# Hybrid decoder trunk on one core: the up projection of feed-forward groups 1 to 3 as seven block products, with five shared weight buffers, and paired weighing in dilated attention

## The chip, the core and the metric

One core of a Trainium2 chip runs the whole kernel. The metric is device microseconds (us) of one launch. Engines: PE (TensorE, matmuls), DVE (VectorE), ACT (ScalarE), POOL (GpSimd) and SP (SyncE, which here issues DMAs). On chip, matmuls read SBUF and accumulate into PSUM. Each engine works through its own queue in order and waits on semaphores.

## What is computed

A decoder trunk of two layers on 512 tokens of width 1024, in float32. Each layer has a token mixer, cross-attention to 256 memory tokens and a feed-forward part; the change is in the last, and a little in the dilated attention of the mixer:

```
h = rms_norm(x, g[4])
f = jnp.square(jax.nn.relu(h @ w_up[l])) @ w_down[l]     # 1024 -> 4096 -> 1024
x = x + rms_norm(f, g[5])
```

In the dilated attention, six heads of width 64 weigh values with softmax probabilities, 128 queries at a time over the keys up to them.

## The kernel before

**Split numbers.** Every operand x of a large matmul is kept as a pair: `hi`, a copy rounded to the type float32r (ACT), and `lo = x - hi` (DVE, which subtracts two SBUF tiles). `three_passes` (L731) multiplies hi by hi, hi by lo and lo by hi, so each 128x128 block of a product takes three matmuls. Weights come in blocks of 512 rows by 512 columns (one 1 MB load by SP), are split into one of two slots of `w_hi` and `w_lo`, and PE may begin with block b when `w_lo` of b is written; ACT may write slot b again when PE has finished block b - 2.

**The feed-forward part of a layer** runs in four groups (g = 0 to 3) of 1024 hidden features.

- *Up projection*: four weight blocks; a block gives four tiles of 128 features by 512 tokens, four chunks deep, so 16 x 12 = 192 matmuls of 512 columns for a group (`up_jobs`, L1025; group 0 begins in `first_up`, L1005, with half tiles of 256 columns). ACT writes relu of each tile to `u` (`relu_up`, L1357), DVE squares it in place (`square_up`, L1509; one operand is PSUM, one SBUF).
- *Down projection*: seven block products in place of eight (the scheme of Strassen and Winograd). POOL makes four sums of weight blocks (L2089, L2094, L2098, L2112), each in two halves of 128x1024, and one difference of the hidden features, `a5` (L2104, two halves of 128x512); DVE makes the other three (`late_sum`, L1493). Each product (`product`, L1037) has 24 matmuls of 512 columns. For each one ACT and DVE split its weight block (`product_hi` L1155, `product_lo` L1479) and its rows (`rows_hi` L1169, `rows_lo` L1486), and DVE adds results from PSUM to `ys` (`add_product`, L1515).

The order is written out by hand. PE's is `PRODUCTS`: m1, m5, m6, m2, m7, m3, m4. Each of ACT, DVE and POOL has an `mlp_group` (L1363, L1882, L2065) that lists its work in its queue's order; `load_group` (L602) does so for SP. POOL's sums of a group run during the up projection of that group. Weight blocks of the up projection land in `w_raw` (2 buffers); those of the down projection in `w_raw`, `w_more` (3) and `w_hs`.

**Dilated attention.** In every second tile of the projections that run beside it, PE weighs one pair of heads (`a_weigh`, L801: 64-column matmuls into bank 3 of `work`), transposes probabilities and scores the next pair (`a_step`, L815).

Of the kernel before, what the change touches and what calls it, by code (L numbers as in the profile page):

```python
# [7 lines left out]
F32 = mybir.dt.float32  # L8
# [8 lines left out]
P = 128  # L17
# [50 lines left out]
PRODUCTS = ("m1", "m5", "m6", "m2", "m7", "m3", "m4")  # L68
ADD_ORDER = ("m1", "m6", "m7", "m3", "m4")
GROUP_BLOCKS = UP_BLOCKS + len(PRODUCTS)  # L70
BLOCKS = HEAD_BLOCKS + GROUPS * GROUP_BLOCKS
RAW_GROUP = UP_BLOCKS + 1
RAWS = HEAD_BLOCKS + GROUPS * RAW_GROUP
# [3 lines left out]
assert HEAD_BLOCKS % WSLOTS == 0 and BLOCKS % WSLOTS == 0 and RAWS % WSLOTS == 0 and GROUPS % 2 == 0 and WSLOTS == KB == 2 and FF == GROUPS * KB * BK * P  # L77


def group_block(g, i):  # L80

    return HEAD_BLOCKS + GROUP_BLOCKS * g + i


def product_block(g, name):

    return group_block(g, UP_BLOCKS + PRODUCTS.index(name))


def raw_at(b):  # L90

    if b < HEAD_BLOCKS:
        return b % WSLOTS, b // WSLOTS
    if b >= BLOCKS:
        return (b - BLOCKS) % WSLOTS, RAWS // WSLOTS
    g, i = divmod(b - HEAD_BLOCKS, GROUP_BLOCKS)
    if i == UP_BLOCKS + PRODUCTS.index("m2"):
        i = UP_BLOCKS + 1
    slot = (i + g) % WSLOTS
    earlier = sum(KB if slot == h % WSLOTS else KB + 1 for h in range(g))  # L100
    return slot, HEAD_BLOCKS // WSLOTS + earlier + i // WSLOTS


def add_number(g, name, i):

    return ADDS * g + 2 * ADD_ORDER.index(name) + i + 1

# [100 lines left out]
BLOCK_TILES = [j[5] for j in JOBS for _ in range(KB)] + GROUPS * ([4] * UP_BLOCKS + [2] * len(PRODUCTS))  # L208
# [33 lines left out]

def unit_step(b, t):
# [10 lines left out]
POOL_LINKS = 41  # L254

# [56 lines left out]
def trunk(nc, x, mem, positions, norm_g, w_in, sgu_w, sgu_b, sgu_ln_g, sgu_ln_b, w_out,  # L312
          x_wq, x_wkv, x_wo, w_up, w_down, c_ident, c_logcount, c_upper, c_decay, c_inv, out):
    weights = {"w_in": w_in, "w_out": w_out, "x_wq": x_wq, "x_wkv": x_wkv, "x_wo": x_wo}
    with ExitStack() as ctx:
# [6 lines left out]
        hT_hi = sb("hT_hi", [P, KC, S], F32R)  # L322
        hT_lo = sb("hT_lo", [P, KC, S], F32R)
        w_hi = sb("w_hi", [P, WSLOTS, BK, 512], F32R)
# [6 lines left out]
        ys = sb("ys", [P, T, D])  # L331
        gains = sb("gains", [P, 3, D])
# [62 lines left out]
        probsT = part("probsT", 44, [P, 2, S])  # L395
# [30 lines left out]
        w_hs = nc.alloc_sbuf_tensor_at("w_hs", [P, BK, 512], F32, offset=hs_start)  # L426
# [48 lines left out]
        q_loaded = [counted(f"q_loaded{i}", 16 * GROUPS) for i in range(4)]  # L475
        t_made = counted("t_made", 8 * GROUPS)
# [5 lines left out]
        relued = counted("relued", UP_TILES * GROUPS)  # L482
# [87 lines left out]
        def _(sp):  # L570
            def load_block(l, b, src):
                cols = src.shape[-1]
                if l is not PROLOGUE:

                    sp.wait_ge(w_lo_done, nth(w_lo_done, l, b - WSLOTS + 1))
                sp.dma_start(w_raw[:, b % WSLOTS, :, 0:cols],
                             src.rearrange("a (k p) c -> p (a k) c", p=P)).then_inc(w_loaded[b % WSLOTS], 16)
# [16 lines left out]
            def split_of(l, g, name):
                sp.wait_ge(w_lo_done, nth(w_lo_done, l, product_block(g, name) + 1))
# [1614 lines left out]
```

## Time and profile before

| | us |
|---|---|
| three runs | 1484.68, 1484.73, 1486.24 (median 1484.73) |
| the profiled execution: its own time | 1484.52 |
| its span, first to last instruction | 1482.4 |
| PE busy in the span | 1468.4 (99%) |
| DVE, ACT, POOL busy | 902.4 (61%), 634.2 (43%), 384.6 (26%) |
| one feed-forward group (1 to 3), start to start on PE | 81.6 |

The granted TensorE clock is a share of 2.4 GHz; its mean over the span is 0.998. An instruction's duration in a timeline runs from its start to its end, including time in which it is held up after it began; the starts of consecutive instructions of an engine are a little closer than the durations, since their beginnings overlap with the ends before them. Matmuls overlap much, so their cost is read from start to start.

### The profile page before, as it was taken

What the parts mean: (1) busy time and instruction counts of PE and PEld (TensorE: products, weight loads), DVE (VectorE), ACT (ScalarE), POOL (GpSimd) and SP (SyncE); (2) the same over time, 40 slices, a digit from 0 to 9 for tenths busy, and PEclk for the clock granted to TensorE, in tenths of its full rate; (3) what the DMA queues carried; (4) which work ended last, traced back from release to release, by engine and by line L of the source; (5) the groups of instructions that cost most, each with busy time, mean ns of one, the idle gap of its engine ahead of it and who ended that gap; (6) DMA issues with size and microseconds to landing.
All of it is one profiled execution on the core that took longest, in us unless ns stands there. A gap on an engine that the chain in (4) does not pass through costs nothing.

```text
span 1482.4 us, 19066 instructions
## 1 busy us (share of the span) xinstructions
PE 1468.4 (99%) x7810; PEld 1257.4 (85%) x7810; DVE 902.4 (61%) x1041; ACT 634.2 (43%) x877; POOL 384.6 (26%) x272
## 2 busy tenths in 40 slices
PE   9999999999999999999999999999999999999997
PEld 7978898889898888888898889988898988888886
DVE  6345554836467566574982465747466584757659
ACT  6335423534344343343653454325444342534344
POOL 2001720300162513315030028102002805151422
PEclk9999999999999999999999999999999999999999
DMA  8522132431324334242363233134203352423402
GB/s 288 178 93 93 46 141 85 149 108 57 114 86 142 113 109 147 61 167 100 114 195 118 64 99 123 58 114 170 86 29 114 115 169 86 141 86 119 137 29 100
DMA packets 83959, 168.39 MB, mean 114 GB/s; under 512 B 3745, under 2 KB 19873, under 8 KB 82849
## 3 DMA queue, kind: packets, MB, share of 16 engines
q1 hardware_dynamic: 82432, 164.90, 33.1%
q10 hardware_dynamic: 1440, 2.27, 0.4%
q8 instruction: 62, 1.02, 0.3%
q14 instruction: 25, 0.20, 0.0%
HBM read 160.87 MB, written 6.29 MB: 113 GB/s over the span
## 4 chain that ended last, share of the span: by engine, by line
PE 94%; DVE 3%; issue 1%; POOL 1%; ACT 1%; DMA 0%; POOLq 0%; DVEq 0%; SPq 0%; ACTq 0%
PE proj L733 26%; PE proj L735 26%; PE proj L734 26%; PE work L733 3%; PE work L735 3%; PE work L734 3%; PE work L762 2%; PE work L798 1%; PE work L809 1%; PE work L788 1%; PE work L889 1%; PE work L868 0%; DVE w_lo L1476 0%; DMA gains<-in_norm_g_dram 0%; PE work L924 0%
## 5 line engine op out<-in xcount | busy, mean ns | idle before, releaser
L1476 DVE TENSOR_TENSOR w_lo<-w_raw,w_hi 128x2048 fp32r<-128x2048 f32 (+1 forms) x103 | 235.6, 2288 | 252.9 <-ACT w_hi L1153 252.7
L733 PE MATMUL proj<-hT_hi,w_hi 128*128 128x512 f32 (+1 forms) x800 | 298.7, 373 | 0.0
L734 PE MATMUL proj<-hT_lo,w_hi 128*128 128x512 f32 (+1 forms) x800 | 297.7, 372 | 0.0
L735 PE MATMUL proj<-hT_hi,w_lo 128*128 128x512 f32 (+1 forms) x800 | 297.7, 372 | 0.0
L1153 ACT ACTIVATE w_hi<-w_raw 128x2048 fp32r<-128x2048 f32 (+1 forms) x103 | 185.2, 1798 | 234.6 <-PE proj L735 234.4
L733 PE MATMUL proj<-w_hi,hT_hi 128*128 128x512 f32 (+1 forms) x640 | 238.1, 372 | 1.1 <-DVE hT_lo L1662 1.1
L735 PE MATMUL proj<-w_hi,hT_lo 128*128 128x512 f32 (+1 forms) x640 | 232.2, 363 | 0.0
L734 PE MATMUL proj<-w_lo,hT_hi 128*128 128x512 f32 (+1 forms) x640 | 231.9, 362 | 0.0
L735 PEld LDWEIGHTS proj<-hT_hi,w_lo 128*128 128x128 f32 x800 | 150.7, 188 | 26.2
L733 PEld LDWEIGHTS proj<-hT_hi,w_hi 128*128 128x128 f32 x800 | 150.7, 188 | 26.1 <-DVE w_lo L1476 0.4
L734 PEld LDWEIGHTS proj<-hT_lo,w_hi 128*128 128x128 f32 x800 | 150.8, 188 | 26.0
L733 PEld LDWEIGHTS proj<-w_hi,hT_hi 128*128 128x128 f32 x640 | 120.6, 188 | 13.9 <-DVE hT_lo L1662 1.6
L735 PEld LDWEIGHTS proj<-w_hi,hT_lo 128*128 128x128 f32 x640 | 120.1, 188 | 12.9
L734 PEld LDWEIGHTS proj<-w_lo,hT_hi 128*128 128x128 f32 x640 | 120.4, 188 | 11.8
L733 PE MATMUL proj<-w_hi,a_hi 128*128 128x512 f32 x320 | 124.7, 390 | 0.0
L735 PE MATMUL proj<-w_hi,a_lo 128*128 128x512 f32 x320 | 124.5, 389 | 0.0
L734 PE MATMUL proj<-w_lo,a_hi 128*128 128x512 f32 x320 | 124.5, 389 | 0.0
L2089 POOL TENSOR_TENSOR w_more<-w_more 128x1024 f32<-128x1024 f32 x16 | 38.1, 2403 | 267.7 <-DVE w_lo L1476 258.8
L2055 POOL TENSOR_SCALAR half_mean<-half_sum 128x4 f32<-128x4 f32 x6 | 2.3, 379 | 322.5 <-ACT half_squares L1195 245.7
L1167 ACT ACTIVATE w_hi<-w_more 128x2048 fp32r<-128x2048 f32 x32 | 61.3, 1916 | 53.8 <-PE proj L735 53.8
L1361 ACT ACTIVATE u<-proj 128x512 f32<-128x512 f32 x64 | 38.1, 595 | 97.1 <-PE proj L735 97.1
L1483 DVE TENSOR_TENSOR w_lo<-w_more,w_hi 128x2048 fp32r<-128x2048 f32 x32 | 73.3, 2290 | 10.1 <-ACT w_hi L1167 10.1
(210 smaller groups left out, 2530.6 us busy)
## 6 DMA issues: line engine op xcount, KB each, us to landing
w_raw<-in_w_up_dram SPq DMA_DIRECT2D x32, 1024.0 KB, 5.7
w_more<-in_w_down_dram SPq DMA_DIRECT2D x24, 1024.0 KB, 5.1
w_raw<-in_w_in_dram SPq DMA_DIRECT2D x28, 768.0 KB, 4.5
w_raw<-in_x_wkv_dram SPq DMA_DIRECT2D x15, 1024.0 KB, 5.1
w_raw<-in_w_out_dram SPq DMA_DIRECT2D x8, 1024.0 KB, 5.1
w_raw<-in_x_wq_dram SPq DMA_DIRECT2D x8, 1024.0 KB, 5.1
w_raw<-in_x_wo_dram SPq DMA_DIRECT2D x8, 1024.0 KB, 5.1
w_hs<-in_w_down_dram SPq DMA_DIRECT2D x8, 1024.0 KB, 5.1
```

What stands on the lines that cost most here:

```text
L733: nc.tensor.matmul(dst, l_hi, r_hi, start=first, stop=False, skip_group_check=more)
L734: nc.tensor.matmul(dst, l_hi, r_lo, start=False, stop=False, skip_group_check=more)
L735: return nc.tensor.matmul(dst, l_lo, r_hi, start=False, stop=last, skip_group_check=more)
L762: mm = nc.tensor.transpose(work[:, 2 * (n % 2) + half, k * P:(k + 1) * P], src[:, c * P:(c + 1) * P], ident[:])
L788: mm = nc.tensor.matmul(work[:, head, 0:n], left[rows, p, q], right[rows, p, 0:n], start=i == 0, stop=i == len(passes) - 1)
L798: mm = nc.tensor.transpose(work[:, 2, j * P:(j + 1) * P], probs[:, u % 2, j * P:(j + 1) * P], ident[:])
L1153: nc.scalar.activation(w_hi[:, slot, :, 0:cols], w_raw[:, raw, :, 0:cols], ACT.Copy).then_inc(w_hi_done, 1)
L1167: nc.scalar.activation(w_hi[:, b % WSLOTS], blocks_of(g)[name], ACT.Copy).then_inc(w_hi_done, 1)
L1361: nc.scalar.activation(u[:, m], proj[:, m % 4], ACT.Relu).then_inc(relued, 1)
L1476: nc.vector.tensor_tensor(w_lo[:, slot, :, 0:cols], w_raw[:, raw, :, 0:cols], w_hi[:, slot, :, 0:cols].bitcast(F32), ALU.subtract).then_in ...
L1483: nc.vector.tensor_tensor(w_lo[:, b % WSLOTS], blocks_of(g)[name], w_hi[:, b % WSLOTS].bitcast(F32), ALU.subtract).then_inc(w_lo_done, 1)
L2089: nc.gpsimd.tensor_tensor(b22[:, k], b12[:, k], b22[:, k], ALU.add).then_inc(t_made, 1)
```

## The change

In groups 1 to 3 the up projection, too, becomes seven block products p1 to p7. The tokens are cut into two halves of 256, so that a product has 48 matmuls of 256 columns. Four combinations of quadrants of the input (t1 to t4) are made once in a layer by POOL (`quadrant_sums`, 11 operations of 128x1024) and split by ACT and DVE. Each up projection is a *phase* of its own, as is each down projection (seven phases in a layer): four loads into a ring of five buffers (`w_raw` and `w_more`), four weight sums on POOL in two halves each. Sums 1 to 4 serve products 7, 6, 5 and 3. The product order is 1, 2, 6, 5, 7, 3, 4 in both. Results of p1, p6 and p5 are copied to `u` by ACT, those of p2, p7 and p3 added there by DVE and squared from SBUF. Group 0's up projection stays as it was. In the dilated attention two pairs of heads are weighed in one step, every fourth tile, and `probsT` has two buffers. Its core:

```diff
-PRODUCTS = ("m1", "m5", "m6", "m2", "m7", "m3", "m4")
+PRODUCTS = ("m1", "m2", "m6", "m5", "m7", "m3", "m4")
+UPS = ("p1", "p2", "p6", "p5", "p7", "p3", "p4")
...
+OPERAND = {"1": "a", "2": "b", "6": "f", "5": "a", "7": "c", "3": "b", "4": "d"}
+SUMS = {"7": 1, "6": 2, "5": 3, "3": 4}
...
+WEIGH_SLOTS = 4
...
+def weighed_at(j):
+
+    return (j - 6, j - 4) if j >= 6 and j % 4 == 2 else ()
...
+            def load_phase(l, p):
+
+                split_of(l, p - 1, "6")
+                sums_made(l, p - 1, SUMS["3"])
+                load_quarter(l, p, "a")
+                split_of(l, p - 1, "5")
+                load_quarter(l, p, "c")
+                split_of(l, p - 1, "7")
+                load_quarter(l, p, "d")
+                split_of(l, p - 1, "3")
+                load_quarter(l, p, "b")
...
-                if j >= 4:
-                    a_weigh(l, j - 4)
                 if 2 <= j < UNITS + 2:
                     a_turn(l, j - 2)
+                if weighed_at(j):
+                    pe.wait_ge(a_out, nth(a_out, l, sum(weighed_by(t) < j for t in range(T))))
+                for u in weighed_at(j):
+                    a_weigh(l, u)
...
+            def up_product(l, g, name):
...
+                pe.wait_ge(w_lo_done, nth(w_lo_done, l, b + 1))
...
+                for i in range(2):
...
+                    for m in range(2 * i, 2 * i + 2):
+                        f = slice(m * P, (m + 1) * P)
+                        at = slice(m % 2 * (S // 2), (m % 2 + 1) * (S // 2))
+                        for k in range(BK):
+                            mm = three_passes(proj[:, (0 if on_x else 2) + i, at], w_hi[:, slot, k, f], w_lo[:, slot, k, f],
+                                              hi[:, k], lo[:, k], fresh and m % 2 == 0 and k == 0, k == BK - 1, more=True)
+                    mm.then_inc(tile_done, 1)
...
-                    if name == "m7" and g == GROUPS - 1 and l < DEPTH - 1:
-                        pe.wait_ge(gathered, nth(gathered, l, 4 if i == 0 else 6))
-                        turn_normed(l, "memk", i)
+                    if (name, i) in MEMORY_TURNS and g == GROUPS - 1 and l < DEPTH - 1:
+                        t = MEMORY_TURNS.index((name, i))
+                        pe.wait_ge(gathered, nth(gathered, l, 6))
+                        turn_normed(l, "memk", t)
```

ACT and DVE in an up projection of groups 1 to 3, and DVE in every down projection:

```diff
+            def later_up(l, g):
+                up_copy(l, g, "p1")
+                product_hi(l, g, "p6")
+                if g == 1:
+                    quadrant_split_hi(l, "t4")
+                product_hi(l, g, "p5")
+                up_copy(l, g, "p6")
+                product_hi(l, g, "p7")
+                rows_hi(l, g, "m1")
+                up_copy(l, g, "p5")
+                product_hi(l, g, "p3")
+                if g == GROUPS - 1 and l < DEPTH - 1:
+                    load_memory(l)
+                product_hi(l, g, "p4")
+                product_hi(l, g, "m1")
+                up_relu(l, g)
+                product_hi(l, g, "m2")
+                rows_hi(l, g, "m2")
...
+            def later_up(l, g):
+                product_lo(l, g, "p6")
+                up_add(l, g, "p2")
+                up_square(l, g, "p2")
+                if g == 1:
+                    quadrant_split_lo(l, "t4")
+                product_lo(l, g, "p5")
+                product_lo(l, g, "p7")
+                rows_lo(l, g, "m1")
+                product_lo(l, g, "p3")
+                up_add(l, g, "p7")
+                up_square(l, g, "p7")
+                product_lo(l, g, "p4")
...
+                up_add(l, g, "p3")
+                up_square(l, g, "p3")
+                product_lo(l, g, "m1")
+                up_square(l, g, "p4")
+                product_lo(l, g, "m2")
+                rows_lo(l, g, "m2")
+
+            def down(l, g):
+                last = g == GROUPS - 1
+                late_sum(l, g, "m6")
+                add_both(l, g, "m1")
+                product_lo(l, g, "m6")
+                rows_lo(l, g, "m6")
+                if last:
+                    gather(l, "c11")
+                rows_lo(l, g, "m5")
+                product_lo(l, g, "m5")
+                late_sum(l, g, "m7")
+                add_both(l, g, "m6")
+                product_lo(l, g, "m7")
+                rows_lo(l, g, "m7")
+                late_sum(l, g, "m4")
...
+                product_lo(l, g, "m3")
+                rows_lo(l, g, "m3")
+                add_both(l, g, "m7")
+                product_lo(l, g, "m4")
+                rows_lo(l, g, "m4")
...
                 if not last:
                     add_both(l, g, "m3")
-                    split_lo(l, group_block(g + 1, 0))
+                    product_lo(l, g + 1, "p1")
                     add_both(l, g, "m4")
+                    product_lo(l, g + 1, "p2")
                     return
```

POOL (`halves` are two halves of a block, 128x1024 each; p counts the phases):

```diff
+            def weight_sums(l, p, numbers):
...
+                for n in numbers:
+                    if n == 1:
+                        loaded("a")
+                        loaded("c")
+                    elif n == 2:
+                        loaded("d")
...
+                            last = product_block(g - 1, "m4") if kind == "p" else (up_block(g, "p4"))
+                            pool.wait_ge(w_lo_done, nth(w_lo_done, l, last + 1))
+                    elif n == 3:
+                        pool.wait_ge(w_lo_done, nth(w_lo_done, l, block("1") + 1))
+                    else:
+                        loaded("b")
+                        pool.wait_ge(w_lo_done, nth(w_lo_done, l, block("2") + 1))
+                    for h, k in enumerate(halves):
...
+                        dst, x, y, op = {1: (c, a, c, ALU.subtract), 2: (f, d, c, ALU.subtract),
+                                         3: (a, f, a, ALU.add), 4: (b, b, f, ALU.subtract)}[n]
+                        nc.gpsimd.tensor_tensor(dst[:, k], x[:, k], y[:, k], op).then_inc(t_made, 1)
...
+                pool.wait_ge(turned_lo, nth(turned_lo, l, 2 * TURNED["n3", T - 1] + 2))
+                quadrant_sums(l, ("t3", "t2", "t1"))
                 for g in range(GROUPS):
-                    mlp_group(l, g)
+                    p = phase_of(g, "down")
+                    if g:
+                        weight_sums(l, p - 1, (3, 4))
+                    weight_sums(l, p, (1, 2))
+                    rows_difference(l, g)
+                    weight_sums(l, p, (3, 4))
+                    if g == 0:
+                        quadrant_sums(l, ("t4",))
+                    if g < GROUPS - 1:
+                        weight_sums(l, p + 1, (1, 2))
```

## Rows read from the trace of the kernel before

**Rows 1.** Page, part 1: busy time, share of the span, instructions of each engine.

```profile
PE 1468.4 (99%) x7810; PEld 1257.4 (85%) x7810; DVE 902.4 (61%) x1041; ACT 634.2 (43%) x877; POOL 384.6 (26%) x272
```

**Rows 2.** Waits of engine PE, the longest: total us, times, longest us.

```profile
PE proj L725 <- POOL state L2040: 1.5, 1, 1.5
```

**Rows 3.** Stretches: us, then PE, PEld, DVE, ACT, POOL busy, PEclk, DMA share, GB/s.

```profile
457.00:495.00 38.00, 38.00 (x169) 31.48 (x168) 30.26 (x28) 19.35 (x14) 0.00 (x0) 1.00 0.44 148
495.00:540.00 45.00, 45.00 (x201) 37.26 (x200) 22.64 (x16) 13.52 (x13) 25.70 (x10) 1.00 0.26 83
```

**Rows 4.** Timeline, engine PE: start us, us, line, operation (shape).

```profile
425.00 0.28 PE L733 MATMUL proj<-hT_hi,w_hi 128*128 128x256 f32 x1
...
434.00 0.28 PE L733 MATMUL proj<-hT_hi,w_hi 128*128 128x256 f32 x1
...
497.82 0.39 PE L733 MATMUL proj<-hT_hi,w_hi 128*128 128x512 f32 x1
...
579.42 0.39 PE L733 MATMUL proj<-hT_hi,w_hi 128*128 128x512 f32 x1
```

**Rows 5.** Timeline, engine DVE, group 0's down projection: start us, us, line, operation.

```profile
461.18 1.28 DVE L1501 TENSOR_TENSOR u<-u,a 128x512 f32<-128x512 f32 x2
462.38 2.29 DVE L1483 TENSOR_TENSOR w_lo<-w_more,w_hi 128x2048 fp32r<-128x2048 f32 x1
464.59 1.22 DVE L1490 TENSOR_TENSOR a_lo<-u,a_hi 128x1024 fp32r<-128x1024 f32 x1
465.72 1.28 DVE L1530 COPY ys<-proj 128x512 f32<-128x512 f32 x2
```

**Rows 6.** Timeline, engines POOL and DVE, first up projection of layer 0.

```profile
425.42 4.76 POOL L2089 TENSOR_TENSOR w_more<-w_more 128x1024 f32<-128x1024 f32 x2 [4.47 <-DVE hT_lo L1618]
...
434.98 6.72 POOL L2098 TENSOR_TENSOR w_more<-w_hs,w_more 128x1024 f32<-128x1024 f32 x2
...
448.85 6.81 POOL L2112 TENSOR_TENSOR w_raw<-w_raw,w_more 128x1024 f32<-128x1024 f32 x2 [1.62 <-DMA w_raw<-in_w_down_dram]
...
436.98 2.51 DVE L1512 SCALAR_TENSOR_TENSOR u<-proj,u 128x512 f32<-128x512 f32 x4
...
451.07 2.33 DVE L1483 TENSOR_TENSOR w_lo<-w_hs,w_hi 128x2048 fp32r<-128x2048 f32 x1 [4.98 <-ACT w_hi L1167]
...
453.33 3.41 DVE L1490 TENSOR_TENSOR a_lo<-a,a_hi 128x1024 fp32r<-128x1024 f32 x1
```

**Rows 7.** Groups by line and shape, POOL and DVE: busy us, mean ns | idle before.

```profile
L2089 POOL TENSOR_TENSOR w_more<-w_more 128x1024 f32<-128x1024 f32 x16 | 38.1, 2403 | 267.7 <-DVE w_lo L1476 258.8 <-DVE hT_lo L1618 8.9
...
L2098 POOL TENSOR_TENSOR w_more<-w_hs,w_more 128x1024 f32<-128x1024 f32 x16 | 54.3, 3417 | 0.6
...
L1483 DVE TENSOR_TENSOR w_lo<-w_hs,w_hi 128x2048 fp32r<-128x2048 f32 x8 | 29.2, 3652 | 49.0 <-ACT w_hi L1167 49.0
```

**Rows 8.** Timeline, one product of group 0's down projection: PE, ACT, DVE.

```profile
470.62 0.39 PE L733 MATMUL proj<-w_hi,a_hi 128*128 128x512 f32 x1
...
470.88 1.92 ACT L1167 ACTIVATE w_hi<-w_raw 128x2048 fp32r<-128x2048 f32 x1 [2.58 <-PE work L735]
...
472.83 2.29 DVE L1483 TENSOR_TENSOR w_lo<-w_raw,w_hi 128x2048 fp32r<-128x2048 f32 x1 [1.35 <-ACT w_hi L1167]
```

**Rows 9.** Timeline, engine PE, weighing in dilated attention.

```profile
148.44 0.88 PE L809 MATMUL work<-probsT,va 128*64 128x128 f32 x12
...
149.25 0.55 PE L798 MATMUL work<-ident,probs 128*128 128x128 f32 x3
...
168.69 0.34 PE L735 MATMUL proj<-w_hi,hT_lo 128*128 128x384 f32 x1
...
168.96 1.09 PE L809 MATMUL work<-probsT,va 128*64 128x128 f32 x16
...
169.98 0.66 PE L798 MATMUL work<-ident,probs 128*128 128x128 f32 x4
```

**Rows 10.** DMA issues: KB each, median us from issue to landing.

```profile
w_more<-in_w_down_dram SPq DMA_DIRECT2D x24, 1024.0 KB, 5.1
```

More of the change, by code:

```diff
@@ L99, in raw_at, with phase_of, phase_buffers @@
-    slot = (i + g) % WSLOTS
-    earlier = sum(KB if slot == h % WSLOTS else KB + 1 for h in range(g))
-    return slot, HEAD_BLOCKS // WSLOTS + earlier + i // WSLOTS
+    assert b >= BLOCKS
+    return (b - BLOCKS) % WSLOTS, RAWS // WSLOTS
+def phase_of(g, kind):
+    return 2 * g - (kind == "up")
+PHASES = 2 * GROUPS - 1
+QUARTERS = ("a", "c", "d", "b")
+def phase_buffers():
+    phases = [{"a": 2, "c": 3, "d": 4, "b": 0, "f": 1}]
+    while len(phases) < PHASES:
+        old = phases[-1]
+        phases.append({"a": old["f"], "c": old["a"], "d": old["c"], "b": old["b"], "f": old["d"]})
+    return phases
@@ L104, in add_number, with load_number, sum_number @@
+BUFFERS = phase_buffers()
+NBUFFERS = 5
+LOADS = [sum(phase[q] == r for phase in BUFFERS for q in QUARTERS) for r in range(NBUFFERS)]
+def load_number(p, q):
+    r = BUFFERS[p][q]
+    return r, sum(phase[k] == r for phase in BUFFERS[:p] for k in QUARTERS) + 1
+OPERAND = {"1": "a", "2": "b", "6": "f", "5": "a", "7": "c", "3": "b", "4": "d"}
+SUMS = {"7": 1, "6": 2, "5": 3, "3": 4}
+def sum_number(p, n, half=1):
+    return 8 * p + 2 * (n - 1) + half + 1
 def add_number(g, name, i):
     return ADDS * g + 2 * ADD_ORDER.index(name) + i + 1
+UP_COPY_ORDER = ("p1", "p6", "p5")
@@ L240, in round_of, with weighed_by @@
     return both, i, slice(first, first + 2), slice(t * P, (t + 2) * P)
+WEIGH_SLOTS = 4
+def weighed_at(j):
+    return (j - 6, j - 4) if j >= 6 and j % 4 == 2 else ()
+def weighed_by(t):
+    last = NH * (t + 1) - 2
+    return next(j for j in range(A_STEPS) if last in weighed_at(j))
 def unit_step(b, t):
@@ L1644, in a_step @@
                     return
-                if j >= 4 and (j - 4) % NH == NH - 2:
-                    t = (j - 4) // NH
-                    dve.wait_ge(weighed, nth(weighed, l, (t + 1) * NH))
-                    nc.vector.tensor_copy(ys[:, t, 0:AW], work[:, 3, 0:AW]).then_inc(a_out, 1)
+                for t in range(T):
+                    if j != weighed_by(t):
+                        continue
+                    dve.wait_ge(weighed, nth(weighed, l, weighed_at(j)[-1] + 2))
+                    first = PAIRS * t % WEIGH_SLOTS
+                    whole = min(PAIRS, WEIGH_SLOTS - first)
+                    copies = [(first, 0, whole)] + ([(0, whole, PAIRS - whole)] if whole < PAIRS else [])
+                    for place, p, n in copies:
+                        last = nc.vector.tensor_copy(ys[:, t, p * P:(p + n) * P], work[:, 3, place * P:(place + n) * P])
+                    last.then_inc(a_out, 1)
                 for u in (j, j + 1):
@@ new lines, in later_up @@
+            def later_up(l, g):
[11 more added lines that the diff above has]
+                product_lo(l, g, "p4")
+                if g == GROUPS - 1 and l < DEPTH - 1:
+                    for t in range(MT):
+                        norm_mem(l, "memk", t)
+                up_add(l, g, "p3")
[4 more added lines that the diff above has]
+                rows_lo(l, g, "m2")
```

565 lines of the change are left out of this document (328 added, 237 removed).

## Prediction

> **What bounds the kernel now.** I read the page's busy shares first, then PE's waits, then a table of stretches, then the timelines of DVE and POOL. PE is busy 99% of the span [rows 1] and its longest wait is 1.5 us, at the start [rows 2]: the kernel ends when PE has streamed its columns. So fewer columns help, as long as the engines that feed PE keep up. The second reading is about those: in group 0's down projection DVE is busy 30.3 of 38 us and POOL not at all; in group 1's up projection DVE 22.6 and POOL 25.7 of 45 [rows 3]. POOL's sums lie where DVE has room.
>
> The timelines show why that matters. A POOL half sum alone takes 2.40 us, two together 4.76. Where a DVE split (both operands in SBUF) falls into the pair, POOL's two take 6.72 or 6.81, longer by one whole split, and a DVE split of rows that takes 1.22 alone takes 3.41 [rows 5, 6]. Add up the stretch from 448.85 to 456.74: two half sums, one split, one split of rows are 2 x 2.36 + 2.21 + 1.13 = 8.06 us of work in 7.89 us elapsed [rows 5, 6]. The two engines take turns and overlap in nothing. Four squares, which read one operand from PSUM, kept their 2.51 us beside a POOL sum [rows 6]. The means show it over both layers: 3.42 for one POOL line against 2.40 for another, 3.65 for the split that meets POOL against 2.29 [rows 5, 7].
>
> **What the change does to PE.** Start to start a 256-column matmul takes (434.00 - 425.00) / 75 = 0.120 us, a 512-column one (579.42 - 497.82) / 360 = 0.2267 [rows 4]. An up projection goes from 192 x 0.2267 = 43.5 us to 7 x 48 x 0.120 = 40.3: 3.2 saved, not the eighth that the block count promises. Six of them: 19.2 us. The Trainium skill (TensorE: Matmul & The Clock Gate, Back-to-back issue gap) gives columns / 2.4 GHz plus 2.5 ns, which would make it 36.7 against 41.4 and 28 us in all, an estimate; this trace measures 0.120 where that gives 0.109, and I go by the trace.
>
> Paired weighing: 16 small matmuls take 1.02 us to the next line, 12 take 0.81, so one is 0.053 and 0.18 is fixed; entering costs 0.27 - 0.17 = 0.10 more than a usual start [rows 9], 0.17 being three quarters of 0.2267. Twelve entries and exits go: 12 x 0.28 = 3.4 us. Its bounds are 0, if the longer burst lets DVE and ACT fall behind, and 3.4; DVE's few extra copies and the second buffer lie under projections that fill the step. I take 3.4.
>
> **What it adds for POOL and DVE.** What counts is time in which the two exclude each other, from back-to-back starts [rows 5, 6]: half sum 2.36, half of the hidden difference 1.3 (an estimate: half the size, a little over half the time), weight split 2.21, split of rows 1.13, half late sum 0.60. The squares of p2, p7 and p3 now read two SBUF operands; the trace shows none such beside POOL, so 0 to 0.6 each; I take 0.6, as for the other two-operand kinds.
>
> A group of 1 to 3 before: DVE 11 splits (24.3), 7 splits of rows (7.9), late sums (3.5); POOL 8 half sums and the difference (21.5): 57 us in 81.6 [rows 4]. After: 14 splits (30.9), 7.9, 3.5, 6 squares (3.6); POOL 16 half sums and the difference (40.4): **86.3 us**, while PE needs 40.3 + 7 x 24 x 0.2267 = 78.4. PE cannot get below 86.3 a group.
>
> The slack at one product says the same. PE begins a down product at 470.62, ACT's split starts at 470.88, DVE's ends at 475.12, and the next product is due at 470.62 + 5.44 = 476.06: 0.9 us to spare [rows 8]. A half sum in front of the split costs up to 2.36.
>
> **Walking one later group**, turn about, from p1 at 0. Until p3 the splits just fit (p3 is a tie between split and sum 1: 0 or 1.4 late, I take 0.7). The split of p4 ends at 34.8; POOL's sum 2 waits for it, and DVE's squares of p3 alternate with its halves: 37.1, 37.7, 40.1, 40.7. Then difference 41.9, split m1 44.1 (due 41.8, PE loses 2.3), difference 45.3, split m2 47.5, half sum 49.9, rows of m2 51.0 (loses 1.5), half sum 53.3, late sum 53.9, half sum 56.2, late sum 56.8, half sum 59.2, split m6 61.4, rows of m6 62.5 (due 56.4, loses 6.0). Then POOL waits for the next phase's first two loads (5.1 us each [rows 10], behind splits m6 and m5), about 72; its sum 1 comes before the rows of m7 and the late sum of m4, which cost 2.3 and 1.4. So 78.4 + 14.2 = 92.6 us, 11.0 more than 81.6.
>
> *Group 0* keeps its matmuls, but from 425.4, POOL's first sum, the pair must fit in eight quadrant half sums for t3, t2, t1 and three for t4 (26.0), its own eight (18.9), the difference (2.6), the next phase's first four (9.4), and on DVE two up splits (4.4), three quadrant splits (3.4), rows (7.9), seven splits (15.5), late sums (3.5), p1 (2.2): 93.8 us, to 519.2, where group 1 began at 497.8 [rows 4, 6]: 21.4 later. *Group 1* has the split of t4 besides, 12.1. *Group 3* has no next phase: 78.4 + 10.5 - 81.6 = 7.3. A layer: 21.4 + 12.1 + 11.0 + 7.3 = 51.8; two layers 103.6.
>
> Costed at nothing: ACT (14 splits of 1.92 are 27 us of a group [rows 8], the copies and rows beside them leave it far from full; p6 waits for the copy of p1, which ends before the split that p6 waits for too); SP (still 32 loads of 1 MB a layer, four in each phase, 20 us of 40; a load that is late holds POOL's sum 1, counted above); the memory load's three DMAs on ACT's queue, moved past the split of p3 (DVE's norm of memory waits for them, with the split of m1 behind it: 0 to 5.1 once, cover is the split and squares before it); the transposes of memory, which now wait for all six gathers with m7's end and m3's second half queued behind (0 to 1.2, once; m3's split comes later on DVE anyway).
>
> The sum stands against the profiled execution, 1484.5 (span 1482.4 and 2.1 around it, 0.2 under the median): 1484.5 + 103.6 - 3.4 = **1584.7**.
>
> **Rivals.** *Full turns* (slower): the walk leaves the pair idle 6 us in a group, and the last group more. If every wait fell well, the bound is all exclusive work after 425.4: POOL 67 half sums and four differences, 168.5; DVE 51 weight splits, 32 of rows and quadrants, 18 squares and the late sums, 173.7; 342 in all, to 767.5, and m4 5.4 more: 772.9, against 497.8 + 3 x 81.6 = 742.6 before. That is 30.3 a layer: 1484.5 + 60.6 - 3.4 = 1541.7. For it: sums are issued early. Against: sums 2, 3 and 4 each wait for a split of the same phase.
>
> *The cover holds* (faster): DVE's split of each product still ends inside the 0.9 us, because it starts ahead of POOL's halves. It decides at one point: whether the exclusive work of a group stays under 78.4 us. Then 1484.5 - 19.2 - 3.4 = 1461.9. For it: POOL has 26% and DVE 61% [rows 1], which sounds like room. Against: the collisions above, at every meeting shown.
>
> *The clock falls* (slower still): PE would idle 6 us before each m6. No row has such a wait; the granted clock is 1.00, the level of 2.4 GHz [rows 3]. The Trainium skill (TensorE: Matmul & The Clock Gate, Part 1) says that an idle array goes back from 2.4 to 1.2 GHz; no run here shows it. As a mechanism of this kernel: at half speed m6 would take 10.9 in place of 5.44, eight times 44 us, of which POOL and DVE go on during about half: 1584.7 + 22 = 1606.
>
> **Chances.** Forecast 0.58 (alone 1555 to 1605), full turns 0.15, clock 0.13, cover holds 0.10, and 0.04 for something between, where the exclusion is partial and eats just the saving, half of it within 0.2%. 0.2%, 3 us, is about what a measurement here can tell from no change. So faster 0.10, same 0.02, slower 0.88. The range reaches from 12 under the full-turns case, holds being a few per cent shorter, to 1612; it leaves out the faster case, the partial one and the upper end of the clock case.
>
> **What would show it.** Right: PE busy clearly under 99%, its waits led by DVE's `w_lo` and `a_lo`, the longest before m6; POOL half sums of 4.5 and splits of 4.5 us all through groups 1 to 3; the first matmul of group 1 near 519. Each step wrong: up products not 5.76 us apart where nothing waits; quadrant sums outside the chain; POOL and DVE operations at their lone durations while both are busy. The prediction is wrong if the two overlap, or if POOL's sums run in stretches where DVE reads PSUM or waits.

## The result, and the profile after

The changed kernel takes 1618.59 us (median of 5 runs, 1614.34 to 1622.95) against 1484.77 for the kernel before: a ratio of 1.0902, 95% interval 1.0889 to 1.0915. It is slower, as forecast, and by 33.9 us more than the 1584.7 of the forecast; the time lies 6.6 us above the upper end of the range.

From the page of the changed kernel: busy times (part 1), the granted clock over the 40 slices (part 2), the chain by engine (part 4).

```profile
PE 1493.5 (92%) x8674; PEld 1307.5 (81%) x8674; DVE 1118.8 (69%) x1107; ACT 675.1 (42%) x903; POOL 650.3 (40%) x342
...
PEclk9999999999988989999999999999999899999998
...
PE 66%; DVE 23%; issue 5%; ACT 3%; DMA 1%; POOL 1%; POOLq 0%; DVEq 0%; ACTq 0%; SPq 0%
```

These answer to [rows 1]. PE was busy 99% of the span and is at 92%; the chain that ended last spends 23% on DVE; and the granted clock, at full speed in every slice before, falls to 8 tenths in both feed-forward parts. PE's waits, in total us, times and the longest, stand beside the 1.5 us of [rows 2]:

```profile
PE proj L855 <- issue: 43.8, 13, 6.5
PE proj L855 <- DVE w_lo L1699: 26.3, 20, 4.1
PE proj L855 <- DVE a_lo L1715: 16.1, 3, 5.4
```

Where a wait is put down to "issue", this view names no engine (m6 below shows what stood there once); the splits `w_lo` and `a_lo` lead all the rest. Next, groups by line and shape (busy us, mean ns | idle before), to lay beside [rows 5, 7]:

```profile
L1699 DVE TENSOR_TENSOR w_lo<-w_raw,w_hi 128x2048 fp32r<-128x2048 f32 x46 | 138.7, 3015 | 32.0 <-ACT w_hi L1321 32.0
...
L1715 DVE TENSOR_TENSOR a_lo<-u,a_hi 128x1024 fp32r<-128x1024 f32 x48 | 95.2, 1984 | 0.0
...
L1726 DVE TENSOR_TENSOR u<-u,a 128x512 f32<-128x512 f32 x16 | 45.4, 2874 | 0.0
...
L1762 DVE SCALAR_TENSOR_TENSOR u<-u 128x512 f32<-128x512 f32 x36 | 42.7, 1226 | 0.0
...
L2382 POOL TENSOR_TENSOR w_more<-w_more 128x1024 f32<-128x1024 f32 x32 | 111.2, 3495 | 88.3 <-DVE w_lo L1699 45.5 <-DMA w_more<-in_w_up_dram 25.8 <-DMA w_more<-in_w_down_dram 17.0
```

Alone, a weight split takes 2.29 us, a split of rows 1.22, two late sums together 1.28 [rows 5]. Here the means are 3.0, 2.0 and 2 x 2.9; the squares with two SBUF operands take 1.23 (0.68 where one operand is PSUM); POOL's half sum takes 3.5 against 2.40. Now the first stretch of [rows 3], one in group 1's down projection, and two short ones that are read below (us, then PE, PEld, DVE, ACT, POOL busy, PEclk, DMA share, GB/s):

```profile
457.00:495.00 38.00, 27.63 (x102) 21.81 (x101) 38.00 (x19) 12.63 (x10) 35.79 (x11) 0.82 0.17 53
572.00:592.00 20.00, 15.13 (x52) 11.93 (x53) 17.73 (x12) 5.13 (x5) 6.99 (x3) 0.83 0.32 105
574.30:577.50 3.20, 3.20 (x8) 2.55 (x9) 3.20 (x2) 0.00 (x0) 3.20 (x2) 0.50 0.00 0
698.80:704.00 5.20, 5.20 (x23) 4.32 (x24) 4.90 (x4) 0.00 (x0) 0.00 (x0) 1.00 0.39 109
```

In group 0's down projection, where POOL had been idle, it is busy 35.8 of 38 us and DVE all 38; PE falls from 38.0 to 27.6, at a clock of 0.82. Last, PE's timeline of layer 0: the first matmuls of p1, m1, m2, m6 and m5 of group 1, of p1 and m7 of group 2, and of p1 of group 3 (start us, us; in brackets the wait before):

```profile
520.02 0.28 PE L855 MATMUL proj<-hT_hi,w_hi 128*128 128x256 f32 x1
...
565.07 0.50 PE L855 MATMUL proj<-w_hi,a_hi 128*128 128x512 f32 x1 [2.03 <-DVE w_lo L1699]
...
574.12 0.69 PE L855 MATMUL work<-w_hi,a_hi 128*128 128x512 f32 x1 [3.30 <-DVE a_lo L1715]
...
584.17 0.52 PE L855 MATMUL proj<-w_hi,a_hi 128*128 128x512 f32 x1 [2.74 <-issue]
...
591.31 0.39 PE L855 MATMUL work<-w_hi,a_hi 128*128 128x512 f32 x1
...
619.20 0.28 PE L855 MATMUL proj<-hT_hi,w_hi 128*128 128x256 f32 x1
...
698.73 0.47 PE L855 MATMUL proj<-w_hi,a_hi 128*128 128x512 f32 x1 [3.30 <-issue]
...
715.52 0.28 PE L855 MATMUL proj<-hT_hi,w_hi 128*128 128x256 f32 x1
```

Group 1 begins at 520.02 (497.82 in [rows 4]), takes 99.2 us where it took 81.6, and group 2 takes 96.3. Group 1's seven up products run to 565.07 and the down products take the other 54.1 us. m2 lasts 7.1 us (its last matmul starts at 581.04), where 24 matmuls of 0.2267 are 5.44; m6, from 584.17 to the start of m5, takes 7.1 too. In the first part of m2 (574.30 to 577.50) the granted clock is 0.50, the level of 1.2 GHz. This is how such a stall arises; the timelines of POOL and DVE ahead of m6:

```profile
566.13 6.76 POOL L2382 TENSOR_TENSOR w_more<-w_more 128x1024 f32<-128x1024 f32 x2
...
572.86 6.13 POOL L2382 TENSOR_TENSOR w_raw<-w_raw,w_more 128x1024 f32<-128x1024 f32 x2
...
566.14 4.54 DVE L1699 TENSOR_TENSOR w_lo<-w_raw,w_hi 128x2048 fp32r<-128x2048 f32 x1
...
570.60 3.38 DVE L1715 TENSOR_TENSOR a_lo<-u,a_hi 128x1024 fp32r<-128x1024 f32 x1
...
573.90 5.64 DVE L1726 TENSOR_TENSOR u<-u,a 128x512 f32<-128x512 f32 x2
...
580.66 2.28 DVE L1699 TENSOR_TENSOR w_lo<-w_more,w_hi 128x2048 fp32r<-128x2048 f32 x1
...
582.86 1.21 DVE L1715 TENSOR_TENSOR a_lo<-u,a_hi 128x1024 fp32r<-128x1024 f32 x1
```

Four half sums of POOL meet a weight split (4.54 us for 2.2), a split of rows (3.38 for 1.13) and two late sums (5.64 for 1.2). DVE is done with these three 13.4 us after it began. Alone they are 4.5 us, the four half sums 9.4: together 14. Behind the late sums DVE's queue still holds an addition, m6's weight split and m6's split of rows, the last two now at their lone durations. That split of rows ends at 584.07, and m6 begins at 584.17.

### The profile page after: what moved, and what is told of

Same layout as the page of the kernel before. It is cut to its first block, busy times and chain, and to the rows that moved or that the text cites. A ratio compares the mean times of both kernels' runs of the same rounds, so it can differ in the third digit from the quotient of the medians.

```text
span 1616.7 us, 21110 instructions
## 1 busy us (share of the span) xinstructions
PE 1493.5 (92%) x8674; PEld 1307.5 (81%) x8674; DVE 1118.8 (69%) x1107; ACT 675.1 (42%) x903; POOL 650.3 (40%) x342
## 3 DMA queue, kind: packets, MB, share of 16 engines
q8 instruction: 69, 1.13, 0.3%
## 4 chain that ended last, share of the span: by engine, by line
PE 66%; DVE 23%; issue 5%; ACT 3%; DMA 1%; POOL 1%; POOLq 0%; DVEq 0%; ACTq 0%; SPq 0%
PE proj L855 19%; PE proj L856 18%; PE proj L857 18%; DVE w_lo L1699 8%; DVE a_lo L1715 3%; DVE u L1726 3%; DVE u L1762 2%; ACT w_hi L1321 2%; PE work L884 1%; PE work L855 1%; DVE t_lo L1709 1%; PE work L857 1%; PE work L856 1%; DVE w_lo L1689 1%; PE work L920 1%
## 5 line engine op out<-in xcount | busy, mean ns | idle before, releaser
L1689 DVE TENSOR_TENSOR w_lo<-w_raw,w_hi 128x2048 fp32r<-128x2048 f32 (+1 forms) x79 | 169.9, 2151 | 188.3 <-ACT w_hi L1308 188.1
L855 PE MATMUL proj<-hT_hi,w_hi 128*128 128x256 f32 (+1 forms) x800 | 258.8, 323 | 6.2 <-DVE w_lo L1699 6.2
L856 PE MATMUL proj<-hT_lo,w_hi 128*128 128x256 f32 (+1 forms) x800 | 257.0, 321 | 0.0
L857 PE MATMUL proj<-hT_hi,w_lo 128*128 128x256 f32 (+1 forms) x800 | 257.0, 321 | 0.0
L1308 ACT ACTIVATE w_hi<-w_raw 128x2048 fp32r<-128x2048 f32 (+1 forms) x79 | 139.2, 1762 | 136.7 <-PE proj L857 131.5
L1699 DVE TENSOR_TENSOR w_lo<-w_more,w_hi 128x2048 fp32r<-128x2048 f32 x52 | 147.6, 2838 | 44.3 <-ACT w_hi L1321 44.3
L1699 DVE TENSOR_TENSOR w_lo<-w_raw,w_hi 128x2048 fp32r<-128x2048 f32 x46 | 138.7, 3015 | 32.0 <-ACT w_hi L1321 32.0
L855 PEld LDWEIGHTS proj<-w_hi,a_hi 128*128 128x128 f32 x320 | 67.3, 210 | 108.4 <-issue 78.7
L2382 POOL TENSOR_TENSOR w_more<-w_more 128x1024 f32<-128x1024 f32 x32 | 111.2, 3495 | 88.3 <-DVE w_lo L1699 45.5
L1321 ACT ACTIVATE w_hi<-w_raw 128x2048 fp32r<-128x2048 f32 x46 | 88.0, 1912 | 125.6 <-PE proj L857 100.0
```

Of the source, the lines that this page charges most:

```text
L855: nc.tensor.matmul(dst, l_hi, r_hi, start=first, stop=False, skip_group_check=more)
L856: nc.tensor.matmul(dst, l_hi, r_lo, start=False, stop=False, skip_group_check=more)
L857: return nc.tensor.matmul(dst, l_lo, r_hi, start=False, stop=last, skip_group_check=more)
L1308: nc.scalar.activation(w_hi[:, slot, :, 0:cols], w_raw[:, raw, :, 0:cols], ACT.Copy).then_inc(w_hi_done, 1)
L1321: nc.scalar.activation(w_hi[:, slot_of(l, b)], operand(p, name), ACT.Copy).then_inc(w_hi_done, 1)
L1689: nc.vector.tensor_tensor(w_lo[:, slot, :, 0:cols], w_raw[:, raw, :, 0:cols], w_hi[:, slot, :, 0:cols].bitcast(F32), ALU.subtract).then_in ...
```

## The experiments

Each run stands beside the kernel before (1484.8 to 1485.2 us). Times are medians; differences without a name are against the 1618.59 of the changed kernel. Code is cut to the lines that changed.

### POOL's sums all but left out

```
-  nc.gpsimd.tensor_tensor(dst[:, k], x[:, k], y[:, k], op).then_inc(t_made, 1)
+  nc.gpsimd.tensor_tensor(dst[:, k, 0:2], x[:, k, 0:2], y[:, k, 0:2], op).then_inc(t_made, 1)
```

(the quadrants' later steps likewise)

> Left out: all but 2 columns of each of POOL's weight sums, and of every step but the first of the row quadrants' sums; waits and order are those of the changed kernel. Theory (POOL's sums and the VectorE operations with two SBUF operands take turns, and TensorE waits for the splits that this stretches): the two first groups lose their +22 us each, the six later groups come down to TensorE's own 78.4 us, so 1455 to 1490 us, and the clock is granted at 1.00 again in the stretches 470 to 500 and 560 to 600. Rival (the seven products on 256 columns or their adds and squares cost more than was counted, whatever POOL does): over 1550 us.

Measured: **1480.38 us**, ratio to before 0.9967 (0.9953 to 0.998), mean clock 0.998. So POOL's sums are what costs 138 us. PE's timeline, first matmul of p1, of m1, and of the next p1:

```profile
499.68 0.28 PE L855 MATMUL proj<-hT_hi,w_hi 128*128 128x256 f32 x1
...
539.90 0.40 PE L855 MATMUL proj<-w_hi,a_hi 128*128 128x512 f32 x1
...
579.97 0.28 PE L855 MATMUL proj<-hT_hi,w_hi 128*128 128x256 f32 x1
```

The up products take 40.2 us, as forecast (40.3). The down products take 40.1, where seven took 38.1: m2 still waits 0.58 us for its rows, and the products after it start 0.1 to 0.3 late. So a later group is worth 1.3 us to the kernel even if the sums cost nothing, not 3.2.

### The wait kept, the traffic taken out

```
+  for i in range(11):
+      at = slice(2 * i, 2 * i + 2)
+      ins = nc.gpsimd.tensor_tensor(dst[:, k, at], x[:, k, at], y[:, k, at], op)
+  ins.then_inc(t_made, 1)
```

(the quadrants' later steps likewise)

> Each POOL sum (but for the first step of each row quadrant) becomes eleven sums of 2 columns, which last about the 2.4 us that one sum lasts alone, so that the wait for POOL's chain stays and its traffic with the SBUF goes; the sums are left out but for these columns. Theory (exclusion): VectorE's splits return to 2.2 us and the time to 1460 to 1500 us. Rival (it is the length of POOL's chain of sums that TensorE waits for, not what it does to VectorE): at least 1590 us.

Measured: **1488.65 us**, 1.0023 (1.0014 to 1.0032). The small sums took 0.36 us each in the mean, and eleven in a row 3.5, as long as the stretched half sums of the changed kernel (2.8 to 3.6); and still 130 of the 138 us are gone. DVE's groups in this run:

```profile
L1699 DVE TENSOR_TENSOR w_lo<-w_raw,w_hi 128x2048 fp32r<-128x2048 f32 x46 | 106.9, 2325 | 39.2 <-ACT w_hi L1321 38.7
...
L1715 DVE TENSOR_TENSOR a_lo<-u,a_hi 128x1024 fp32r<-128x1024 f32 x48 | 58.4, 1218 | 0.0
```

The splits are back at 2.3 and 1.2 us. The length of POOL's chain is worth 8 us; what POOL's reading and writing does to DVE is worth 130. The rival is out.

### Either half of the weight sums

```
+  at = slice(0, 2 if p % 2 else 512)       # the other run: p % 2 == 0
+  nc.gpsimd.tensor_tensor(dst[:, k, at], x[:, k, at], y[:, k, at], op).then_inc(t_made, 1)
```

> POOL's weight sums of the three up phases are cut to 2 columns; those of the down phases and the quadrants stay whole. Theory A (the total binds, and what an up phase leaves over runs into the down phase behind it): the exclusive work of a later group falls from 86 to some 67 us, under TensorE's 78, so the later groups come to 80 to 85 us and the time to 1510 to 1540 us (the first group keeps its +22 us but for two sums of the next phase). Theory B (the stalls belong to the phase they stand in; in the changed kernel the seven up products of group 1 are 45.1 us long against 40.2 without sums, the down products 54.1 against 40.1): only some 5 us in each of six groups, 1585 to 1595 us.

> The other half: POOL's weight sums of the four down phases are cut to 2 columns; those of the up phases and the quadrants stay whole. Theory A: the later groups come to 80 to 85 us again, and the first group loses most of its +22 us as well, 1485 to 1515 us. Theory B: some 14 us less in each of six later groups and 10 to 15 in each first group, 1500 to 1520 us, with the up products still at 44 to 45 us a group (theory A has them at 40 to 42).

Measured: without the up phases' sums **1590.38 us** (28.2 less), without the down phases' **1518.78** (99.8 less). PE's timeline, p1, m1, next p1; first without the up sums, then without the down sums:

```profile
516.19 0.28 PE L855 MATMUL proj<-hT_hi,w_hi 128*128 128x256 f32 x1
...
560.01 0.50 PE L855 MATMUL proj<-w_hi,a_hi 128*128 128x512 f32 x1 [2.04 <-DVE w_lo L1699]
...
609.74 0.28 PE L855 MATMUL proj<-hT_hi,w_hi 128*128 128x256 f32 x1
```

```profile
507.80 0.39 PE L855 MATMUL proj<-hT_hi,w_hi 128*128 128x256 f32 x1 [0.18 <-DVE w_lo L1699]
...
549.06 0.40 PE L855 MATMUL proj<-w_hi,a_hi 128*128 128x512 f32 x1
...
592.90 0.28 PE L855 MATMUL proj<-hT_hi,w_hi 128*128 128x256 f32 x1
```

Theory B holds where the two differ most: without the up sums group 1 still takes 93.6 us, and m1 its wait of 2.04. Without the down sums the group takes 85.1, the up products 41.3 (theory A's figure), so a part of what an up phase seemed to lose came from the phase before. There are 12 sums a layer in up phases and 16 in down phases; one costs 1.2 us in the former (28.2 / 24) and 3.1 in the latter (99.8 / 32), where DVE also splits rows and makes late sums. The kernel before kept POOL out of that stretch: 0.00 us busy against 25.7 in the up projection [rows 3].

### The sums in smaller pieces

```
-  nc.gpsimd.tensor_tensor(dst[:, k], x[:, k], y[:, k], op).then_inc(t_made, 1)
+  first, second = slice(0, 256), slice(256, 512)
+  nc.gpsimd.tensor_tensor(dst[:, k, first], x[:, k, first], y[:, k, first], op)
+  nc.gpsimd.tensor_tensor(dst[:, k, second], x[:, k, second], y[:, k, second], op).then_inc(t_made, 1)
```

(the quadrants' steps likewise)

> Each POOL sum of 128x1024 becomes two of 128x512, with the same total. Theory A (an operation waits for the one of the other engine that runs, and then they alternate; so the length of one sum is what a split pays): a split of 2.2 us pays 1.2 us or so in place of 2.4, if it goes ahead after one piece, and the time falls by 20 to 50 us, 1570 to 1600. Theory B (the two engines' total work is what counts, in whatever pieces): 1612 to 1625 us.

Measured: **1580.95 us**, 37.6 less, with nothing left out. POOL and DVE at the place of the collision shown above:

```profile
567.16 2.27 POOL L2383 TENSOR_TENSOR w_more<-w_more 128x512 f32<-128x512 f32 x1
...
563.05 3.00 DVE L1699 TENSOR_TENSOR w_lo<-w_raw,w_hi 128x2048 fp32r<-128x2048 f32 x1 [0.36 <-ACT w_hi L1321]
...
565.97 2.31 DVE L1715 TENSOR_TENSOR a_lo<-u,a_hi 128x1024 fp32r<-128x1024 f32 x1
...
568.21 3.47 DVE L1726 TENSOR_TENSOR u<-u,a 128x512 f32<-128x512 f32 x2
```

Split 3.00 for 4.54, rows 2.31 for 3.38, late sums 3.47 for 5.64. Here it is the length of the one operation in front that a VectorE operation pays, as theory A has it: the rows take 1.1 us more than the 1.22 they take alone, about half of a half sum's 2.40. Over the whole run the gain is spread unevenly. The late sums fall from 2.87 us to 1.77 in the mean, but the weight splits hardly (3.02 and 2.84 to 2.68 and 2.82) and the splits of rows hardly (1.98 to 1.94); that more of them now meet a piece of a sum is likely, but was not counted. The Trainium skill (SBUF — State Buffer, Who interferes with whom) describes this as a lock that one engine holds for its whole instruction, between GpSimd's reads and VectorE operations with two SBUF inputs; the traces agree, and add that the two take turns operation by operation. Its advice to break up Scalar and Vector instructions that make bubbles on other engines (Perfetto Trace Analysis, Optimizing Scalar/DVE Operations) was followed here on GpSimd's, and is worth 2.3%.

### The row quadrants

```
+  at = slice(0, 2) if i else slice(0, S // 2)
+  nc.gpsimd.tensor_tensor(whole[:, :, at], x[:, :, at], y[:, :, at], op).then_inc(quadrant_step, 1)
```

> Of the eleven steps of the row quadrants' sums all but the first of each quadrant are cut to 2 columns: seven POOL operations of 2.4 us and more are left out in each layer, six of them ahead of the first group's down products or beside them. Theory (the first group's +22 us is POOL's exclusive work on these quadrants, in front of the weight sums): 15 to 30 us less in two layers, 1588 to 1604 us, all of it before group 1's first product. Rival (the first group is held by the weight sums and the rows' splits, as the later ones): less than 6 us gained.

Measured: **1604.00 us**, 14.6 less, just under the expected 15 to 30. Group 1 begins at 512.30 in place of 520.02. It then takes 2.8 us less, and groups 2 and 3 together 2.5 more, so over the layer the gain lies in group 0; but it is a third of group 0's 22 us. Most of the rest belongs to the weight sums of its down phase: without those group 1 began at 507.80.

### TensorE kept busy in the stalls

```
+  fill = {"m2": 4, "m6": 12, "m7": 14}.get(name, 0)
+  if name != "m2":
+      keep_busy(fill, 0)
   pe.wait_ge(w_lo_done, nth(w_lo_done, l, b + 1))
+  if name == "m2":
+      keep_busy(fill, 0)
   pe.wait_ge(a_lo_done, nth(a_lo_done, l, len(PRODUCTS) * g + n + 1))
```

(each a product of zeros, 128x512 float32, in a free bank; ahead of both waits for m6 and m7, between them for m2)

> Products of zeros on TensorE ahead of the waits of the down products m2 (4 of them, 0.9 us), m6 (12, 2.7 us) and m7 (14, 3.2 us) in all groups, into a bank that is free there; nothing else is changed. Theory (the products behind the stalls last 7.1 to 7.8 us in place of 5.44 because the clock falls in the stalls): with the stalls filled they last 5.4 to 5.8 us, some 5 us less in each of eight groups, 1575 to 1600 us. Rival (these products are slow for another reason, so the fill buys nothing): 1612 us or more, by as much as the fill outlasts the waits.

Measured: 1722.17 us. By the time alone this is the rival's case (1612 or more), but the fill was not what had been meant, and the run decides nothing by its time. PE's timeline, the fill ahead of m6 in group 1, then m6 and m5:

```profile
588.99 10.46 PE L847 MATMUL proj<-state 128*128 128x512 f32 x24
...
598.89 0.80 PE L855 MATMUL proj<-w_hi,a_hi 128*128 128x512 f32 x1
...
604.76 0.39 PE L855 MATMUL work<-w_hi,a_hi 128*128 128x512 f32 x1
```

Twelve zero products (24 records: each product leaves two) take 9.9 us to the first matmul of m6, not 2.7. A product of these float32 zeros took 0.83 us where the float32r products it had been sized by take 0.2267, and PE was held up by its own fill. What the run does show is m6 behind the fill: 5.87 us, not 7.1. The same with 1, 3 and 3 products:

> The zero products of the longer fill took 0.83 us each where 0.23 had been meant, and outlasted the waits; here 1 of them stands ahead of m2 (0.8 us), 3 ahead of m6 and 3 ahead of m7 (2.5 us each). Theory A (the fallen clock is time of its own): products m2, m6, m7 and m5 last 5.5 to 5.9 us in place of 7.1 to 7.8, and with that some 4 us less in each of eight groups, 1580 to 1595 us. Theory B (VectorE and POOL set the pace; a slow TensorE only gives them time to catch up): the products are as short, but the waits ahead of the next ones grow by what is won, 1605 to 1620 us.

Measured: **1601.50 us** (1.0786, 1.077 to 1.0802), 17.1 less, between the two. Stretches of m2 and m6, then of m5, m7 and m3, in the columns used before:

```profile
567.00:585.00 18.00, 16.35 (x66) 11.85 (x65) 17.62 (x11) 5.72 (x4) 9.26 (x4) 1.00 0.22 68
585.00:611.00 26.00, 24.99 (x104) 18.99 (x102) 22.34 (x13) 10.52 (x7) 12.55 (x4) 1.00 0.35 116
```

The clock is granted at 1.00 (0.83 in the changed kernel's 572 to 592), and m2, m6 and m7 last 5.9, 5.6 and 5.6 us in group 1. But m1, which has no fill ahead of it, now takes 7.2 behind its wait of 2.0. Time lost in slow products, over 5.44 us each, in us (from a product's first matmul to its last; m3 of group 3, which holds other matmuls, is left out):

| group | changed kernel, layers 0 and 1 | with this fill, layers 0 and 1 |
|---|---|---|
| 0 | 7.0, 6.8 | 3.9, 3.7 |
| 1 | 5.1, 2.5 | 2.2, 0 |
| 2 | 2.3, 3.8 | 0, 1.7 |
| 3 | 5.0, 3.4 | 3.8, 2.2 |
| all | 35.9 | 17.5 |

The fill removes about half of it, 18 us, and the time falls by 17.1. So what the products win comes back, as theory A has it; the time stays above A's range because the other half is still there, mostly in products without a fill or where the fill ended before the wait did. Group by group the waits move, as theory B expects: ahead of m6 in group 1 the fill and the wait behind it last 4.4 us where the wait had been 2.7. In the sum they do not eat the gain.

### The weight sums on VectorE

```
-  nc.gpsimd.tensor_tensor(dst[:, k], x[:, k], y[:, k], op).then_inc(t_made, 1)    # two halves
+  nc.vector.tensor_tensor(dst, x, y, op).then_inc(t_made, 2)                      # whole, in DVE's order
```

> The weight sums move from POOL (two halves of 2.4 us, 4.8 us for a sum) to VectorE (one operation of some 2.2 us), each placed in VectorE's order ahead of a split that doesn't need it; POOL keeps the rows' difference and the quadrants. Nothing is left out. Theory (the work that excludes the other engine binds): 4 sums of a phase take 8.8 us in place of 19.2, the later groups come to 80 to 85 us each and the first group to +8 to +15 us over the kernel before, 1485 to 1530 us. Rival (the sums bind by being in the chain of the splits, on whichever engine; VectorE becomes the bound): above 1560 us.

Measured: **1544.42 us**, 74.2 less, with nothing left out, and above the expected 1485 to 1530. DVE's groups, then the first matmuls of groups 1 and 2:

```profile
L2170 DVE TENSOR_TENSOR w_more<-w_more 128x2048 f32<-128x2048 f32 x16 | 36.5, 2283 | 0.0
...
L1699 DVE TENSOR_TENSOR w_lo<-w_raw,w_hi 128x2048 fp32r<-128x2048 f32 x46 | 111.4, 2421 | 23.6 <-ACT w_hi L1321 23.3
```

```profile
511.83 0.28 PE L855 MATMUL proj<-hT_hi,w_hi 128*128 128x256 f32 x1
...
600.01 0.28 PE L855 MATMUL proj<-hT_hi,w_hi 128*128 128x256 f32 x1
```

A sum costs 2.3 us in place of twice 3.5, and the splits are back at 2.4. A later group still takes 88.2 us: the sums now stand in the queue ahead of the splits (2.14 us of wait before m2, 1.84 before m7 in group 1, and both products take 7.2 us behind them). The time lies between the two expectations: exclusion was the larger part of the loss, and a fuller DVE queue takes the place of some of it.

### The paired weighing alone

The edits of `a_weigh`, `a_step`, `probsT` and the copies to `ys` from the change, in the kernel before:

```
-                    a_weigh(l, j - 4)
...
+                for u in weighed_at(j):
+                    a_weigh(l, u)
```

> The kernel before with the paired weighing of the dilated attention alone. The forecast's step: TensorE's gaps of the attention shrink by 1.7 us in each layer, -3.4 us, 1481.3 us. Rival, from the trace of the changed kernel (the step after the attention starts 0.1 us earlier there): the units wait for VectorE's and ScalarE's chain whichever way they are weighed, -0.2 us, 1484.3 to 1484.8 us.

Measured: **1481.66 us**, ratio 0.9976 (0.9967 to 0.9986): 3.2 us less (0.2%), and a version that beats both kernels. The rival had come from the changed kernel's profile alone. POOL's timeline, its first normalisation of layer 0 and its first after the cross-attention, in the kernel before, in the changed one and in this one:

```profile
31.15 1.25 POOL L2048 TENSOR_SCALAR meansq<-sumsq 128x1 f32<-128x1 f32 x1 [4.65 <-ACT squares L1190]
...
416.24 2.07 POOL L2048 TENSOR_SCALAR meansq<-sumsq 128x1 f32<-128x1 f32 x1 [1.50 <-ACT squares L1190]
```

```profile
32.22 1.25 POOL L2330 TENSOR_SCALAR meansq<-sumsq 128x1 f32<-128x1 f32 x1 [4.31 <-ACT squares L1376]
...
416.15 2.06 POOL L2330 TENSOR_SCALAR meansq<-sumsq 128x1 f32<-128x1 f32 x1 [1.51 <-ACT squares L1376]
```

```profile
31.36 1.25 POOL L2070 TENSOR_SCALAR meansq<-sumsq 128x1 f32<-128x1 f32 x1 [4.80 <-ACT squares L1206]
...
414.88 2.06 POOL L2070 TENSOR_SCALAR meansq<-sumsq 128x1 f32<-128x1 f32 x1 [1.51 <-ACT squares L1206]
```

From the one to the other is 385.09 us before, 383.93 in the changed kernel and 383.52 here. The changed kernel's profiled execution began 1.1 us late and so came to the same place at the same time; the gain was there. The late start belongs to that execution: PE's first matmul of a product starts at 15.2 us in it, and at 14.0 to 14.6 in the nine runs made from the changed kernel.

## Why the prediction was right or wrong

**Right: what a 256-column product costs.** 5.76 us for 48 was forecast; p1 to p2 is 5.75, and the seven take 40.2 us with the sums left out.

**Right: the weighing.** -3.4 forecast, -3.2 measured.

**Right: exclusion as the cause, and its prices.** The sums at a few columns, and the small sums of full length, take the loss away; the splits return to their lone durations. That the squares with two SBUF operands count too was an assumption, and their mean of 1.23 against 0.68 bears it out.

**Right in the number, and not shown term by term: group 0.** +21.4 forecast, +22.2 measured, group 1 at 520.02 for 519.2. But the sum behind it is one unbroken chain, in which the seven quadrant steps that were left out count 16.5 us (7 x 2.36); leaving them out brought group 1 only 7.7 forward. So part of this agreement is luck.

**Right in sum, and mostly in place: the waits of a later group.** The walk had 14.2 us (0.7 at p3, 2.3 at m1, 1.5 at m2, 6.0 at m6, 2.3 at m7, 1.4 at m3). Group 2 has 13.8: 0.7 at p6, 1.3 at p3, 2.0 at m1, 1.1 at m2, 5.4 at m6, 3.3 at m7. Counted from p1, the walk had m1, m2 and m6 begin at 44.1, 51.0 and 62.5; in group 2 they begin at 45.0, 51.8 and 62.9. One due time in the walk is off: 41.8 for m1 holds 1.4 us for p3, where the sum took 0.7. By its own times the waits add up to 15.0. The walk was the better half of the argument; the 86.3 us of exclusive work against 78.4 was the weaker. Work that excludes each other can be under TensorE's time over the group and still stall it: taking the up sums out leaves some 67 us of it, and a group of 93.6. What counts is which sums meet the splits in the down products.

**Wrong: the step from those waits to the time.** "So 78.4 + 14.2 = 92.6 us" took products at full speed behind every wait, and the clock was put in a rival of its own, priced at 22 us on m6 alone and given 0.13. But waits of this size and the fall of the clock came together. Before, the granted clock was 1.00 and nothing stalled; here it is 0.82 and 0.83 in two stretches with stalls, and 0.50, the level of 1.2 GHz, in the first part of m2. Not m6 alone but m1, m2 and m7 too last 6.9 to 8.3 us behind the longer waits, in place of 5.44. In groups 1 to 3 this is 22 us over both layers (the table above), and it stands in no term of the sum. That the rival's price was also 22 us is luck: it had been counted on m6 alone, in eight groups, for half of its loss.

The Trainium skill (TensorE: Matmul & The Clock Gate, Part 1) says that an idle array goes back to 1.2 GHz, which no run had shown then. The trace agrees in that the clock fell beside these waits and nowhere else in the feed-forward part. It did not fall behind each of them: m2 of group 1 and m7 of group 2 both waited 3.30 us, and the first began at 0.50 while the second ran at 1.00 throughout (698.80 to 704.00). With the stalls filled, groups 1 and 2 take 93.5 and 93.4 us, 0.9 and 0.8 over the walk's 92.6, though the fill also moves the waits.

**Wrong, and smaller: 5.44 us for a down product.** In the changed kernel products start 0.1 to 0.3 us late even without sums, so a later group has about 1.7 us more than 78.4, some 10 us in six groups. The cause of these late starts stays open. With some 3 us in each first group they are also why *the cover holds* was no case at all: it promised 1461.9, and with the sums all but gone the kernel takes 1480.4.

Together, for layer 0 (forecast, then measured): group 0 21.4 and 22.2; group 1 12.1 and 17.6; group 2 11.0 and 14.7; group 3, to the first product of the next layer's memory, 7.3 and 14.3. That is 51.8 against 68.8. Read in the same way, layer 1 has 67.1 to its last product. The two are 32.3 us over the forecast: 22 by the clock, some 10 by the late starts and 2 in group 0, less what the waits came out short. The rest is the weighing: in the profiled execution, which began 1.1 us late, it shows only 1.6 of its 3.4 us. Group 3 of layer 0 missed most: its waits were close (10.5 forecast, 10.8 measured), and it lost 5.0 to the clock and 1.7 to the late starts.

What was not tried: the squares kept on a PSUM operand, another order of the down sums, and the clock's share in group 0, where DVE is busy without a break beside the slow products.

## What to carry to other kernels

Where TensorE is the bound, check whether a spare engine that is given work excludes the one that feeds TensorE: here GpSimd's sums, which read SBUF beside VectorE's two-operand splits, cost 138 us, more than the whole loss of 134, and leaving out those in the stretch where VectorE had the least room brought 100 of it back. When a forecast contains waits of TensorE, let the clock fall in the same sum and not in a rival. And price a small part of a change by itself: the paired weighing was worth 0.2% alone and could not be seen beside the rest.

## What the runs showed of the hardware

- Cutting POOL's operations in two, with the same total, took 37.6 us off: where the two meet, a VectorE operation with two SBUF operands waits for the POOL operation that runs, not for the queue behind it.
- Eleven small POOL sums in a row, 3.5 us together in the mean, left VectorE's splits at 2.33 us, where one long sum of like length made them 3.0 on average.
- A TensorE product of 128x512 float32 zeros took 0.83 us (9.9 for twelve) where float32r ones take 0.2267.
- TensorE's granted clock fell to 0.50 (1.2 GHz) in products behind waits, and the length of the one wait did not decide it: behind two waits of 3.30 us it fell once and stayed at 1.00 once.
